# Where the last tile's raw weight units land, and three orderings near the end, in a gated two-branch decoder layer on 8 cores

### What does this kernel compute?

```python
u = layer_norm(x) * (1 + scale) + shift              # x: 1024 x 1024, float32
z, xbc, dt_raw, sc_b, sc_c, sc_x, sc_g = split(u @ w_in)
xs, bm, cm = split(silu(causal_depthwise_conv(xbc, conv_ssm_w, conv_ssm_b)))
dt = softplus(dt_raw + dt_bias)
y = ssd_chunked_scan(xs * dt, dt * -exp(a_log), bm, cm)   # 8 groups, 32 heads, state 128
y = (y + d_skip * xs) * silu(z)
y = y * rsqrt(mean(y * y, per group) + eps) * ssm_norm_w
y_a = y @ w_branch_a
v = causal_depthwise_conv(sc_c * sc_x, conv_sc_w)
y_b = (silu(sc_g) * sc_b * v) @ w_branch_b
g_a, g_b = split(sigmoid(u @ w_gate + b_gate))
mixed = (g_a * y_a + g_b * y_b) @ w_out
out = layer_norm(alpha * x + gate * mixed) * ln_g + ln_b
```

### What was edited?

Eight raw slots instead of four lie in the low half of `u`, and they begin one unit later, with the first unit of WB0 instead of the unit of WA13. Four are in the first 512 columns (loaded once tile 23 is projected), four in the other 512 columns (loaded once GT0 is multiplied); units in between go on through the three old slots. WA13's unit goes into an old slot. The root of group 6 moves on GpSimd from behind the last unit of GT0 to behind its third. WA15 writes a bank of `pair`, and the mix reads it there. The SiLU of tile 23 is done as two halves, and each half's transposes wait for their own.

```diff
@@ -68,7 +68,8 @@
 N_ROWS = R_C + D
 
 RAW, RING = 3, 5
-TAIL_RAW = 4
+TAIL_RAW = 8
+TAIL_EARLY = 4
 AHEAD = RING - 1
 CV = 2
 X_BY_SCALAR = 5
@@ -258,7 +259,7 @@
     stats_e, mv_e, rstd_e = stats[:].rearrange("p a b c -> p (a b) c"), mv[:, 0, :], rstd[:, 0:1]
     assert top[0] <= nc.sbuf_usable_end, (top[0], nc.sbuf_usable_end)
 
-    raw_tail = place("raw_tail", [P, 2 * TAIL_RAW, 1024], at=u_at + 32 * 1024)
+    raw_tail = place("raw_tail", [P, KT, SEQ], at=u_at + 32 * 1024)
     mx = place("mx", [P, D], at=u_at)
     m_f = place("m_f", [P, KT, P], at=u_at + 4096)
     res = place("res", [P, D], at=u_at + 12288)
@@ -295,7 +296,7 @@
     mod_ready, gate_s, b1_s = S("mod_ready"), S("gate_steps"), S("scale_bias_plus_one")
     x_filled, uf_s, um_s, uhi_s = S("x_filled"), S("u_written"), S("u_masked"), S("u_hi")
     ulo_pool, ulo_vec = S("u_lo_by_pool"), S("u_lo_by_vector")
-    tap_s, conv_s, silu_s = S("first_tap"), S("taps_added"), S("tile_ready")
+    tap_s, conv_s, silu_s, silu_half_s = S("first_tap"), S("taps_added"), S("tile_ready"), S("last_tile_half_ready")
     dt_sum_s, dts, dta, exp_a_s = S("dt_parts_added"), S("dt_steps"), S("dt_act_steps"), S("exp_a_ready")
     bo_s = S("b_own_copied")
     c_s, c_ready, v_s = S("c_taps"), S("c_ready"), S("v_steps")
@@ -313,7 +314,8 @@
     win_jobs = [job for job in jobs if job[0] in WINDOWS]
     win_count = win_jobs.index
 
-    tail = unit[("WA", 2 * GROUPS - 3)]
+    tail = unit[("WB", 0)]
+    last_branch_bank = pair[0][:, 0:HALF]
 
     def raw_slot(n):
 
@@ -321,7 +323,9 @@
         if m < 0:
             return n % RAW
         turn = m % (RAW + TAIL_RAW)
-        return RAW + turn if turn < TAIL_RAW else (tail - RAW + turn - TAIL_RAW) % RAW
+        if TAIL_EARLY <= turn < TAIL_EARLY + RAW:
+            return (tail - RAW + turn - TAIL_EARLY) % RAW
+        return RAW + (turn if turn < TAIL_EARLY else turn - RAW)
 
     def raw_loads(n):
 
@@ -331,7 +335,8 @@
         slot = raw_slot(n)
         if slot < RAW:
             return raw[:, slot, :].rearrange("p (j c) -> p j c", j=2)
-        return raw_tail[:, 2 * (slot - RAW):2 * (slot - RAW) + 2, 0:HALF]
+        h, s = divmod(slot - RAW, TAIL_EARLY)
+        return raw_tail[:, 2 * s:2 * s + 2, HALF * h:HALF * (h + 1)]
 
     def hi_unit(n):
         return w_hi[:, n % RING, :].rearrange("p (j c) -> p j c", j=2)
@@ -399,10 +404,12 @@
                     sp.dma_start(wm[0:1, m % MOD_RING, :], rows_in[0:1, R_MOD:R_MOD + D]).then_inc(mod_in[m % MOD_RING], 16)
 
             def load_unit(n):
-                if tail <= n < tail + TAIL_RAW:
+                if tail <= n < tail + TAIL_EARLY:
                     wait_used(sp, ("P", 3 * GROUPS - 1))
+                elif tail + TAIL_EARLY + RAW <= n < tail + RAW + TAIL_RAW:
+                    wait_used(sp, ("GT", 0))
                 elif n >= RAW:
-                    before = n - (RAW + TAIL_RAW if n >= tail else RAW)
+                    before = n - (RAW + TAIL_RAW if n >= tail + RAW + TAIL_RAW else RAW + TAIL_EARLY if n >= tail else RAW)
                     if before in whole_units:
                         sp.wait_ge(used, before + 1)
                     else:
@@ -565,7 +572,13 @@
                         split_hi(unit[job] - 1 + RING)
                 elif kind == "conv":
                     act.wait_ge(conv_s, 3 * (i + 1))
-                    a_.activation(cv[:, i % CV, :], cv[:, i % CV, :], ACT.Silu).then_inc(silu_s, 1)
+                    if i < 3 * GROUPS - 1:
+                        a_.activation(cv[:, i % CV, :], cv[:, i % CV, :], ACT.Silu).then_inc(silu_s, 1)
+                    else:
+                        for h in range(2):
+                            hs = slice(HALF * h, HALF * (h + 1))
+                            a_.activation(cv[:, i % CV, hs], cv[:, i % CV, hs], ACT.Silu
+                                          ).then_inc(silu_s if h else silu_half_s, 1)
                 elif kind == "dtT":
                     act.wait_ge(dts, 1)
                     a_.activation(dtv[2][:], dtv[1][:], ACT.Exp, scale=-1.0).then_inc(dta, 1)
@@ -718,7 +731,7 @@
             g_.tensor_tensor(wdt[:, :, HEADS:2 * HEADS], wdt_raw[:], wdt[:, :, 0:HEADS], ALU.subtract).then_inc(wdt_lo_s, 1)
             am_at = {unit[("P", min(3 * g + 3, 3 * GROUPS - 1))]: g for g in range(GROUPS)}
             root_at = {unit[("WA", 2 * g)]: g for g in range(GROUPS - 2)}
-            root_at[last_unit(("GT", 0))] = GROUPS - 2
+            root_at[unit[("GT", 0)] + 2] = GROUPS - 2
             root_at[last_unit(("WB", 3))] = GROUPS - 1
             for n in range(2, n_units):
                 if not lo_by_vector(n) and n not in whole_units:
@@ -1000,7 +1013,8 @@
                     o, h = ofill[job], slice(HALF * i, HALF * (i + 1))
                     wait_used(dve, job)
                     dve.wait_ge(y_rstd_s, GROUPS)
-                    v.scalar_tensor_tensor(out=mx[:, h], in0=ow[o % 2][:], scalar=y_rstd[:, GROUPS - 1:GROUPS],
+                    branch = last_branch_bank if i else ow[o % 2][:]
+                    v.scalar_tensor_tensor(out=mx[:, h], in0=branch, scalar=y_rstd[:, GROUPS - 1:GROUPS],
                                            in1=tg[:, h], op0=ALU.mult, op1=ALU.mult).then_inc(o_free[o % 2], 1)
                     wait_o_read(dve, o)
                     dve.wait_ge(mb_s, 4 * i + 4)
@@ -1205,8 +1219,11 @@
                         mm(bank[:, 0:HEADS * (CH - 1 - d)], ones[:], a_t[:, d:CH - 1, :], start=False, stop=d == CH - 2)
                     mm(bank[:, 256:256 + HEADS], tri[:], a_t[:, CH - 1, :], start=True, stop=True).then_inc(t_filled, 1)
                 elif kind == "T":
-                    pe.wait_ge(silu_s, i + 1)
                     for h in range(2):
+                        if i == 3 * GROUPS - 1 and h == 0:
+                            pe.wait_ge(silu_half_s, 1)
+                        else:
+                            pe.wait_ge(silu_s, i + 1)
                         bank = t_bank(t + h)
                         for c in range(3 if h and tile_kind(i)[1] == 0 else 4):
                             last = tr(bank[:, P * c:P * (c + 1)],
@@ -1293,7 +1310,7 @@
                     last.then_inc(t_filled, 1)
                 elif kind == "WA":
                     g = i // 2
-                    bank, s = o_bank(o), n % RING
+                    bank, s = last_branch_bank if i == 2 * GROUPS - 1 else o_bank(o), n % RING
                     wait_t_read(pe, tfill[("yT", g)])
                     wait_lo(pe, n)
                     for j in range(2):
```

### What does the profiler show before the change?

How to read it: one execution, slowest core, us unless ns; L and a number is a source line. 1 busy time by engine, 2 the same in 40 slices (tenths; PEclk the granted TensorE clock), 3 DMA queues, 4 the chain that set the end, 5 groups by cost and what they waited for, 6 DMA issues and landing times.

```text
span 544.5 us, 6967 instructions; the slowest of 8 cores (541.3 to 544.5 us)
## 1 busy us (share of the span) xinstructions
PE 513.8 (94%) x2568; PEld 423.0 (78%) x2568; DVE 261.5 (48%) x403; ACT 231.4 (42%) x308; POOL 298.1 (55%) x427
## 2 busy tenths in 40 slices
PE   2389999999999999999999999999999999999984
PEld 0278688888888888888888888888878888887543
DVE  3898866234424254516532643265326316326525
ACT  0577676443264335533452245234514273353220
POOL 1564545864386659585690679056903685494400
PEclk9999999999999999999999999999999999999999
DMA  8999324744066343943571265134341542339792
GB/s 237 335 341 277 111 73 155 221 157 163 18 186 222 117 156 100 295 141 116 181 232 39 92 214 180 40 116 155 91 141 40 159 164 85 100 111 296 211 293 88
DMA packets 26340, 87.78 MB, mean 161 GB/s; under 512 B 2882, under 2 KB 3138, under 8 KB 26308
## 3 DMA queue, kind: packets, MB, share of 16 engines
q1 hardware_dynamic: 26308, 87.35, 50.4%
HBM read 86.81 MB, written 0.52 MB: 160 GB/s over the span
## 4 chain that ended last, share of the span: by engine, by line
PE 90%; DMA 4%; DVE 2%; POOL 1%; ACT 1%; issue 0%; SPq 0%; DVEq 0%; POOLq 0%
PE pair L1075 15%; PE pair L1077 15%; PE pair L1076 15%; PE ows L1222 8%; PE ows L1075 5%; PE ows L1077 5%; PE ows L1076 5%; PE tbs L1277 4%; PE tbs L1212 3%; PE pair L1136 3%; DMA raw_tail<-w_units 3%; PE ows L1100 3%; DMA xt<-x 2%; PE pair L1143 1%; PE tbs L1126 1%; PE tbs L1285 1%
## 5 line engine op out<-in xcount | busy, mean ns | idle before, releaser
L664 POOL TENSOR_TENSOR w_lo<-raw,w_hi 128x256 fp32r<-128x256 f32 x336 | 245.3, 767 | 172.5 <-ACT w_hi L497 172.3
L1075 PE MATMUL pair<-u,w_hi 128*128 128x512 f32 x352 | 139.8, 397 | 0.0
L1077 PE MATMUL pair<-u,w_lo 128*128 128x512 f32 x352 | 137.3, 390 | 0.0
L1076 PE MATMUL pair<-u,w_hi 128*128 128x512 f32 x352 | 137.2, 390 | 0.0
L871 DVE SCALAR_TENSOR_TENSOR cv<-pair,par,cv 128x1023 f32<-128x1023 f32 (+2 forms) x72 | 92.0, 1279 | 25.7 <-ACT cv L559 24.0
L497 ACT CAST w_hi<-raw 128x1024 fp32r<-128x1024 f32 x85 | 86.2, 1043 | 23.7 <-DMA raw<-w_units 23.7
L1077 PEld LDWEIGHTS pair<-u,w_lo 128*128 128x128 f32 x352 | 66.1, 188 | 14.0
L1075 PEld LDWEIGHTS pair<-u,w_hi 128*128 128x128 f32 x352 | 66.1, 188 | 13.4 <-issue 0.2
L1076 PEld LDWEIGHTS pair<-u,w_hi 128*128 128x128 f32 x352 | 66.2, 188 | 13.2 <-issue 0.2
L898 DVE TENSOR_TENSOR xw<-tbs,wdec 128x512 f32<-128x512 f32 x32 | 20.6, 685 | 92.8 <-PE tbs L1212 92.8
L568 ACT ACTIVATE cv<-cv 128x1024 f32<-128x1024 f32 x24 | 25.3, 1060 | 81.8 <-DVE cv L871 81.7
(11 more groups left out here) (187 smaller groups left out, 626.6 us busy)
## 6 DMA issues: line engine op xcount, KB each, us to landing
raw<-w_units SPq DMA_DIRECT2D x92, 512.0 KB, 4.4
w_win<-w_windows SPq DMA_DIRECT2D x24, 512.0 KB, 6.8
w_sc<-w_mod SPq DMA_DIRECT2D x16, 512.0 KB, 18.1
raw_tail<-w_units SPq DMA_DIRECT2D x12, 512.0 KB, 7.8
xt<-x SPq DMA_DIRECT2D x8, 512.0 KB, 10.2
wm<-w_mod_gate SPq DMA_DIRECT2D x8, 512.0 KB, 5.1
bg_row<-rows SPq DMA_DIRECT2D x3, 256.0 KB, 6.0
x_own<-x SPq DMA_DIRECT2D x1, 512.0 KB, 9.2
```

The source lines that it names most:

```text
L664: last = g_.tensor_tensor(lo_unit(n)[:, j, cs], raw_unit(n)[:, j, cs], hi_unit(n)[:, j, cs], ALU.subtract)
L1075: mm(bank, s_hi, m_hi, start=start, stop=False)
L1076: mm(bank, s_hi, m_lo, start=False, stop=False)
L1077: return mm(bank, s_lo, m_hi, start=False, stop=stop)
```

### What were the times without the change?

| | |
|---|---|
| median of 3 runs | 548.53 us (547.64 to 548.80) |
| the profiled execution's own time | 546.73 us |
| its span on the slowest core (6) | 544.5 us |
| spans of cores 0 to 7 | 542.5, 542.5, 542.7, 543.2, 544.5, 542.8, 544.5, 541.3 us |
| TensorE busy | 513.8 us (94%), granted clock 0.994 to 0.998 |
| VectorE, ScalarE, GpSimd busy | 261.5, 231.4, 298.1 us (48%, 42%, 55%) |
| chain that ended last | PE 90%, DMA 4%, DVE 2%, POOL 1%, ACT 1% |
| waits of PE after 484 us, core 6 | DMA 1.1 (WO2), POOL 0.9 (WA13), DVE 0.3 (WA15), ACT 0.2 (T23) us |
| the same, core 4 | DMA 1.1, POOL 0.9, DVE 0.3, ACT 0.6 us |
| the same, core 0 | DMA 0.3, POOL 0.9, DVE 0.3 us |
| landing of units in `raw` after 480 us | 3.2 to 11.9 us, median 6.0 |

### Faster or slower?

The edit saved 0.65% of the run time.

The changed kernel takes 544.53 us (median of 4 runs, 544.16 to 544.77) against 548.66 us before (4 runs, 547.64 to 549.28): ratio 0.9935, 95% interval 0.992 to 0.995. On a second chip it took 543.68 us against 547.87, ratio 0.9914, interval 0.988 to 0.995. The ratios are not quite the quotients of the medians (0.9925 and 0.9924). Executions in which one die ran at a lower granted clock are left out of them. The forecast was 545.7 us, so the kernel is faster as forecast, by 4.1 us between the medians instead of 2.8.

What follows compares the result with a forecast made beforehand. TensorE was taken to bound the kernel everywhere; core 6's four gaps sum to about 3.2 us from start to start, but cores 4 and 6 were said to lose about 2.9, giving 545.7 us, range 544.5 to 547.2.

Steps and rivals of the forecast that it cites:

- The gaps of TensorE as the measure of the change: Core 6 behind the last projection: four TensorE gaps are the change's worth, about 0.4, 1.1, 0.5 and 1.2, or 3.2 us.
- no new wait: After the change nothing new holds TensorE up; state7 needs VectorE's copies of tile 23 with some 0.3 us to spare.
- WA13's unit in an old slot: Loaded into an old slot, WA13's unit lands near 491.5, is ready near 495.6, before TensorE wants it at about 496.1.
- The halves of the SiLU come off the path as well: At tile 23, the SiLU's halves no longer hold TensorE up; gap there 0.25 us, about 0.4 from start to start.
- The second transfer: WO2's unit, issued at 519.64 after WB3, takes 8.92 us; with eleven slots issued near 508, removing a 1.05 us gap.
- the sum: Cores 4 and 6, the slowest, lose about 2.9 us; core 0 loses about 2 but begins 2 lower; time 545.7 us.
- The way to a slower kernel: WA13's unit beside four others lands in 11.9 us, is ready at 501.7, 4.1 later; time 551.0 us; slower: 0.03.

### Why the forecast had the sign and the mechanism right, and the size too small

**The main cause.** With four spare slots the last weight units found no free slot in time. The second unit of WO1 could be issued only when WB3 had been multiplied, and the second unit of WO3 only when the first unit of WO0 had been. Where they held TensorE up, they took 7.3 to 9.0 us to land (8.92 for WO1 on core 6, 8.36 for WO3 on core 1) against 7 to 8 us of work in between. So TensorE waited 0 to 1.5 us by core, 0.87 on average (mT1 to the last matmul 11.81 us, 10.94 without the wait): on five cores ahead of WO1, on two ahead of WO3. Eight slots let these transfers start early: with eight slots and nothing else changed the kernel took 546.06 us against 547.87, ratio 0.996, and the wait was gone on every core. That is 1.8 of the 4.2 us that the whole change brought on that chip; root, bank and the beginning at WB0's unit bring the other 2.4 together. But these count only with the eight slots. With all of the change but the eight slots the kernel took 547.54 us against 547.41; with root, bank and SiLU halves alone 548.20 against 547.87. A transfer that starts at WB3's end starts there whatever the work behind it, so 0.59 us saved in between (the bank of WA15) is waited for again: mT1 to the last matmul rose to 12.51 and 12.34 us in these two kernels.

**The gaps of TensorE as the measure of the change: right.** The forecast took four gaps behind the last projection of core 6 for the whole worth of the change, about 3.2 us from start to start (0.4, 1.1, 0.5 and 1.2). They measured 3.50 us: T23 0.41, WA13 1.21, WA15 0.58, WO1 1.28, and 0.02 elsewhere. All are gone on all cores. It saw no new wait; none shows, though WA13 to mT0 took 0.15 us more on cores 0 and 3.

**WA13's unit in an old slot: right.** It forecast the low part ready some 0.5 us before TensorE needs it; it was ready at 497.09, 0.47 us before WA13 began. T23 to WA13 fell from between 1.36 and 2.01 us to 0.79 on every core, the pace of the transposes. The root, of which the forecast said nothing, has the larger share of it on average: with eight slots from WB0's unit as the only change T23 to WA13 went from 1.64 to 1.36 on average, 0.57 us above 0.79, since GpSimd did the root between two low parts.

**"The halves of the SiLU come off the path as well": wrong as a gain of the halves.** With eight slots from WB0's unit and one SiLU, T22 to T23 was already 7.71 us, as with halves. With halves and the old four slots it was still 8.27 and 8.60 on two cores, because the SiLU stands behind the high part of WA13's unit, which waited 4.63 us for its transfer on core 6. With eight slots that begin at WA13's unit, and one SiLU, it was 8.32 and 8.94. Loading WA13's unit early, into an old slot, took this wait away, not the halves.

**The second transfer: right in kind, wrong in name.** The forecast ascribed the wait of 1.05 us to WO2's unit. The matmuls ahead of it in TensorE's timeline (8 of WO2) and the order of issue show that it was WO1's second unit, as also where the table of the profile before names WO2. On cores 1 and 2 it was WO3's.

**The step that failed: the sum.** The forecast counted 3.2 us of gaps on core 6, but wrote without a reason that cores 4 and 6 lose 2.9 us (core 0 about 2), and took 2.8 off the time. The traces give 3.62, 3.50 and 2.32. The time went down by 4.1 us between the medians. The other part is the metric. The time is that of the slowest core of each run, and the waits taken away differed by core: T22 to the end ranged over 2.66 us before (54.76 to 57.42) and over 0.27 after. On one chip the mean core gained 2.7 us (543.4 to 540.7) and the slowest 4.0 (545.9 to 541.9); with eight slots alone 0.9 and 1.8. A forecast from one core's gaps has no term for that. It also took the gaps from an execution of 546.73 us, which is faster than any compared run of that kernel, and subtracted them from a median of 548.53.

**How near the miss is to noise.** 544.53 us lies at the very end of the stated range, 544.5 to 547.2, that the range still holds it is luck. By ratio the forecast, 0.9948, lies at the upper edge of both intervals (0.992 to 0.995 and 0.988 to 0.9948). The medians show the larger gain on both chips, 4.1 and 4.2 us.

**The way to a slower kernel: did not happen.** The forecast's way to a slower kernel was that WA13's unit lands late beside four others. Its high part waited 0.46 us for TensorE's WA12, not for the transfer.

**Left open.** With all of the change but the eight slots, T22 to the end took 55.29 us against 56.10 before, in traces from two different chips. On one chip the times differ by nothing (mean core 543.0 against 543.3, slowest 545.0 against 545.2). Some 0.5 us of this is not explained; there is no trace of the kernel before on that chip. So it is shown that the gain is gone without the eight slots, but the wait behind mT1 gives back only 0.7 of the 1.5 us saved ahead of it. T22 itself began at 486.03 to 487.46 us before and at 485.95 to 489.06 after, on core 6 1.6 us later; why is open, and it is a reason why the spans of the two traces (544.5 and 542.6 us) differ by less than the medians. How much beginning at WB0's unit instead of WA13's brings by itself was not timed on one chip: eight slots from WB0's unit gave 0.9959 on one, eight from WA13's unit 0.996 on another. In the traces T22 to WA13 was 9.07 and 9.57 us. What root and bank bring beside eight slots was not timed one by one.

### What carries over to other kernels?

When a late transfer is released by work shortly ahead of its use, shortening the work between only lengthens the wait: free the transfer first, then tune the rest, and judge each part with the others in place. Look at the DMA share ahead of a wait for data: here it was 0.67 before the wait and 0.95 around it, and more slots, not more bandwidth, took the wait away. Where the slowest of eight cores sets the time, a wait that varies from core to core can cost more than its mean: here the mean core gained 2.7 us and the slowest 4.0. Compare the traced execution with the median before its gaps are taken off the median.

### What did the runs show of the hardware?

The landing of a 512 KB unit depends on what is queued with it: 3.2 us at the least after 480 us before the change, 7.3 to 9.7 where it held TensorE up ahead of WO1 or WO3 (before the change and in the kernels with four slots), and 7.1 to 14.1 (median 10.5) for the twelve transfers into the eight slots after the change (core 6: DMA share 0.78 from 488 to 500 us, then 1.00 at 323 GB/s); there none of it was waited for. The same work of TensorE from T22 to the last matmul repeats within 0.2 us across cores and chips once no transfer is waited for.
